# A decoder layer on one core: the first compression product with its weights held in the array and the token blocks streamed, both halves in one matmul

## The chip, the cores and the metric

One Trainium2 chip, one of its cores, one launch. The metric is the device time of the launch in microseconds (us), as the median of the timed runs.

## The reference, cut to what matters

The kernel computes one whole decoder layer: norms, one input projection, three groups of attention-like heads, an output projection, an MLP and a gated embedding. The part at hand is the compression of keys and values in the first head group:

```python
def _compress(x, pos, w1, w2):          # once for keys, once for values
    n_cmp = (S - CMP_BLOCK) // CMP_STRIDE + 1          # 31 blocks of 32 tokens
    ...
    flat = blocks.reshape(B, Hk, n_cmp, CMP_BLOCK * Dh)  # 2 heads, 31 blocks, 2048 values
    return jax.nn.silu(flat @ w1) @ w2                   # w1: 2048 x 256, w2: 256 x 64
```

So `flat @ w1` has 62 rows (2 heads by 31 blocks), 2048 values to sum over and 256 hidden columns, for keys (b = 0) and for values (b = 1).

## The kernel before

Every large product is made in three parts. A float32 operand is split into a high part (a copy in the type fp32r, by ScalarE) and a low part (the rest, a subtraction by VectorE), and `three` issues high by high, high by low and low by high as three matmuls into one PSUM bank. fp32r matmuls are one instruction and one record each; a plain fp32 matmul is one instruction and two records in the profile, except transposes.

The work around the change is an order written out by hand, the list `steps`, which every engine runs through, each doing its part of a step and waiting on semaphores for the others. Weights come as panels of 128 by 2048 from SyncE's DMA queue into `raw`, and are split into `Whi` and `Wlo`, two of each. Step `("gemm", g)` on TensorE uses panel g. Panels 6 to 13 (`H_PANELS`) hold one quarter of `w1` each (1024 columns: four groups m of 128 rows by 256 hidden columns) beside 128 columns of the input projection. In such a step TensorE first makes the four groups of the first compression product, and then one projection job of 24 matmuls with 512 columns. Panels 6 to 9 are for keys, 10 to 13 for values.

Before these steps the step `cmp_im2col` lays the token blocks out in `CT` (62 values for each of 2 times 16 groups m), and `cmp_split` splits them into `Uhi` and `Ulo`, 1984 values a partition, in one instruction on each engine (lines 880 and 1432). The first compression product then takes the token blocks as the weights of the array (124 columns of `uh` or `ul`, of which 62 count and the rest is the next group, which nobody reads) and streams 256 hidden columns:

```python
o = b * 992 + (4 * part + m) * 62
last = three(job_bank(n)[0:124, 0:256], (uh[:, o:o + 124], ul[:, o:o + 124]),
             W(g, m * 256, (m + 1) * 256), part == 0 and m == 0, part == 3 and m == 3)
```

Its result lies in PSUM with the 62 token blocks on partitions. ScalarE copies it to `CHN` (line 856), takes the sigmoid of all of it after the values' part (line 859), VectorE multiplies (step `hidden_gate`, line 1451, ahead of the last gemm step), and then the second product needs it with the hidden columns on partitions: the step `cmp_turn_hidden`, between the last gemm step and the step `nsa`, has four transposes on TensorE (line 1973) and one copy on ScalarE (line 895) into `CH`. `cmp_mlp` (lines 2100 and 2105) is the second product; it stands in `nsa` behind the first scores (line 2014) and the first three-part products of a later job (`spread(0)`).

The scores for the compressed keys (`cmp_scores`, line 2117) come three units later in `nsa`.

Of the kernel before, what the change touches and what calls it, by code (L numbers as in the profile page):

```python
# [16 lines left out]
P = 128  # L17
# [87 lines left out]
def build(nc, xn, xt, wst, gpre, gvec, gpost, pos, w2, ctab, lmask, eye, out):  # L105
# [3 lines left out]
    with ctx:  # L109
# [3 lines left out]
        def sem(name):  # L113
            return ctx.enter_context(nc.semaphore(name))
# [20 lines left out]
        def view(a, n):  # L135
            return arena[:, a:a + n]
# [41 lines left out]
        CT = view(aC, 1984).rearrange("p (b m k n) -> p b m k n", b=2, m=16, k=NKV)  # L178
        CA = view(aC + 2048, 1024).rearrange("p (b k u) -> p b k u", b=2, k=NKV)
# [4 lines left out]
        CHa = aC + 2816  # L184
        CH = view(CHa, 248).rearrange("p (b j n) -> p b j n", b=2, j=2)
# [133 lines left out]
        chT_mm = sem("chT_mm")  # L319
        chT_ev = sem("chT_ev")  # L320
# [44 lines left out]
        jobs = []  # L365
# [8 lines left out]
        def h_job(g, b):  # L374

            jobs.append((g, "H", 0, b, None, CHN[0:2 * NC, b, :], 1.0))

# [36 lines left out]
        def job_bank(n):  # L414

            return PB[BANK[n]]
# [28 lines left out]
        for g in range(14):  # L445
            if g == 13:
                steps.append(("hidden_gate",))
# [32 lines left out]
        steps += [("cmp_turn_hidden",), ("nsa",)]  # L480
# [248 lines left out]
        def _(pool):  # L729
# [8 lines left out]
            for u in (Uhi, Ulo):  # L738
                nc.gpsimd.memset(u[:, 3, 448:512].bitcast(fp32), 0.0).then_inc(z_done, 1)
# [4 lines left out]
            pool.wait_ge(z_done, 6)  # L744
# [3 lines left out]
            pool.wait_ge(z_done, 8)  # L748
# [11 lines left out]
        def _(act):  # L760
# [42 lines left out]
            for step in steps:  # L803
# [37 lines left out]
                elif step[0] == "gemm":  # L841
# [3 lines left out]
                    for n in panel_jobs[step[1]]:  # L845
# [32 lines left out]
                elif step[0] == "cmp_split":  # L878
                    act.wait_ge(ct_done, 1)
                    nc.scalar.activation(Uhi[:, :, :].rearrange("p a t -> p (a t)")[:, 0:1984],  # L880
                                         view(aC, 1984), ACT.Copy).then_inc(ct_hi, 1)
# [5 lines left out]
                elif step[0] == "gates":  # L887
                    act.wait_ge(*evac_of(last_plain(jobs_by[5])))
                    act.wait_ge(*evac_of(last_scaled(jobs_by[5])))
                    act.wait_ge(ct_lo, 1)  # L890
# [305 lines left out]
        def _(dve):  # L1196
# [127 lines left out]
            for step in steps:  # L1324
# [94 lines left out]
                elif step[0] == "level_mm":  # L1419
                    lev = step[1]  # L1420
                    dve.wait_ge(hg_mm, lev + 1)
                    for h in range(2):
                        dve.wait_ge(*((z_done, 5) if lev == 0 else (hg_ev, 2 * (lev - 1) + h + 1)))
# [5 lines left out]
                elif step[0] == "cmp_split":  # L1429
                    dve.wait_ge(ct_hi, 1)  # L1430
                    dve.wait_ge(ct_done, 1)
                    V2.tensor_tensor(Ulo[:, :, :].rearrange("p a t -> p (a t)")[:, 0:1984], view(aC, 1984),
                                     Uhi[:, :, :].rearrange("p a t -> p (a t)")[:, 0:1984].bitcast(fp32),
                                     ALU.subtract).then_inc(ct_lo, 1)
                elif step[0] == "cmp_im2col":
                    dve.wait_ge(cmp_in, 8 * 16)
                    for b in range(2):
                        if b:
                            lo_half(5, 0)
                        for k in range(NKV):  # L1440
                            for mh in range(2):
# [4 lines left out]
                                if b == 1 and k == 1 and mh == 1:  # L1446
                                    ins.then_inc(ct_done, 1)
                elif step[0] == "hidden_gate":
                    chn = CHN[0:2 * NC, :, :].rearrange("p b j -> p (b j)")
                    dve.wait_ge(gate_sig, 3)  # L1450
                    V2.tensor_tensor(chn, chn, CHS[0:2 * NC, :], ALU.mult).then_inc(ch_done, 1)
# [4 lines left out]
                elif step[0] == "nsa":  # L1456
# [15 lines left out]
                    def cmp_keys():  # L1472
                        dve.wait_ge(z_done, 4)
# [339 lines left out]
        def _(pe):  # L1813
# [44 lines left out]
            for step in steps:  # L1858
                if step[0] == "gemm":
# [22 lines left out]
                    if g in H_PANELS:  # L1882
                        b, part = (g - 6) // 4, (g - 6) % 4
                        n = H_JOB[b]
                        if part == 0:
                            pe.wait_ge(ct_lo, 1)
                            pe.wait_ge(z_done, 2)
                            pe.wait_ge(*evac_of(bank_free(n)))
                        uh = Uhi[:, :, :].rearrange("p a t -> p (a t)")
                        ul = Ulo[:, :, :].rearrange("p a t -> p (a t)")  # L1890
# [76 lines left out]
                elif step[0] == "cmp_turn_hidden":  # L1967
                    pe.wait_ge(ch_done, 1)
                    pe.wait_ge(eye_in, 16)
                    pe.wait_ge(rs_done, 1)  # L1970
                    for b in range(2):
                        for j in range(2):
                            last = nc.tensor.transpose(PB[OB][:, (2 * b + j) * 62:(2 * b + j + 1) * 62],
                                                       CHN[0:2 * NC, b, j * P:(j + 1) * P], ident[0:2 * NC, 0:2 * NC])
                    last.then_inc(chT_mm, 1)
# [19 lines left out]
                elif step[0] == "hg_norm":  # L1995
                    pe.wait_ge(hgo_sq, 2)
                    pe.wait_ge(z_done, 8)
                    for j in range(2):
                        mm(PB[6 + j][:, :], ones, SQ[:, j, :], start=True, stop=True).then_inc(ms_mm, 1)
                elif step[0] == "nsa":  # L2000
# [460 lines left out]
```

## Time and profile before

| | |
|---|---|
| median of 3 timed runs | 706.97 us (706.49 to 707.06) |
| span of the profiled execution, first to last instruction | 705.8 us |
| TensorE busy | 699.6 us (99%) |
| VectorE busy | 465.3 us (66%) |
| ScalarE busy | 359.8 us (51%) |
| mean granted TensorE clock | 0.998 |

The page gives the profiled execution's span alone. The timed runs are 0.7 to 1.3 us above it, which is what lies before the first and behind the last instruction, and the difference from one execution to the next. A matmul's record is longer than the step from its start to the next one's start, since matmuls overlap in the array: times on TensorE are to be read from start to start. PEld is the weight load that comes with each matmul.

### The profile page before, as it was taken

Reading aid. Unit: us, or ns where it says so; the run is one execution under the profiler, and the core shown is the slowest. Engines: PE = TensorE matmul, PEld = TensorE weight load, DVE = VectorE, ACT = ScalarE, POOL = GpSimd, SP = SyncE. Lnnn points to the kernel's source line nnn. Section 1 sums busy time; section 2 is a strip of 40 time slices with the busy share of each in tenths; the row PEclk is TensorE's granted clock in tenths of the full one; section 3 lists DMA queues with packets and bytes.
Section 4 is the critical chain, followed back from the end, with each engine's and each line's share of the span. In section 5 each row is a group of like instructions: output and inputs, shape, how many; then the busy total and the mean of one; then the engine's idle time right before and its main releaser. Section 6 shows DMA issues by size and latency. Waiting matters only on the chain.

```text
span 705.8 us, 10032 instructions
## 1 busy us (share of the span) xinstructions
PE 699.6 (99%) x4064; PEld 558.0 (79%) x4064; DVE 465.3 (66%) x693; ACT 359.8 (51%) x561; POOL 12.5 (2%) x21
## 2 busy tenths in 40 slices
PE   9999999999999999999999999999999999999997
PEld 8889888877565657888887888878887888888887
DVE  5599964566766654355479748694669758728744
ACT  6756543655665664339455444543445443245661
POOL 1100000000000000003000000000000000000000
PEclk9999999999999999999999999999999999999999
DMA  9924333330211003911313241134112223223012
GB/s 329 370 87 154 121 120 121 120 127 12 71 61 45 16 2 127 380 60 59 120 32 112 113 162 60 59 120 179 59 60 77 103 90 119 83 98 119 10 61 110
DMA packets 15422, 76.40 MB, mean 108 GB/s; under 512 B 2000, under 2 KB 4080, under 8 KB 7824
## 3 DMA queue, kind: packets, MB, share of 16 engines
q1 hardware_dynamic: 14976, 72.92, 28.6%
q0 software_dynamic: 256, 2.84, 1.1%
q8 instruction: 32, 0.52, 0.3%
q14 instruction: 14, 0.11, 0.1%
q10 hardware_dynamic: 144, 0.00, 0.0%
HBM read 72.61 MB, written 2.10 MB: 106 GB/s over the span
## 4 chain that ended last, share of the span: by engine, by line
PE 94%; DVE 3%; issue 2%; ACT 1%; POOL 0%; DVEq 0%; ACTq 0%; POOLq 0%
PE bank L1818 28%; PE bank L1819 26%; PE bank L1820 26%; PE bank L2014 2%; PE bank L2156 2%; PE bank L2144 2%; PE bank L1942 1%; PE bank L1870 1%; DVE arena L1786 1%; PE bank L2032 1%; PE bank L1992 1%; PE bank L2160 0%; DVE Xlo L1627 0%; PE bank L2117 0%; PE bank L2027 0%
## 5 line engine op out<-in xcount | busy, mean ns | idle before, releaser
L1818 PE MATMUL bank<-Xhi,Whi 128*128 128x512 f32 (+1 forms) x480 | 187.7, 391 | 0.3 <-DVE Xlo L1612 0.3
L1820 PE MATMUL bank<-Xhi,Wlo 128*128 128x512 f32 (+1 forms) x480 | 185.3, 386 | 0.0
L1819 PE MATMUL bank<-Xlo,Whi 128*128 128x512 f32 (+1 forms) x480 | 185.2, 386 | 0.0
L1818 PE MATMUL bank<-Whi,Uhi 128*128 128x512 f32 (+1 forms) x304 | 116.9, 385 | 0.1
L1819 PE MATMUL bank<-Wlo,Uhi 128*128 128x512 f32 (+1 forms) x304 | 114.9, 378 | 0.0
L1820 PE MATMUL bank<-Whi,Ulo 128*128 128x512 f32 (+1 forms) x304 | 114.9, 378 | 0.0
L1818 PEld LDWEIGHTS bank<-Xhi,Whi 128*128 128x128 f32 x480 | 90.1, 188 | 25.1 <-issue 5.5
L1820 PEld LDWEIGHTS bank<-Xhi,Wlo 128*128 128x128 f32 x480 | 90.2, 188 | 18.4
L1819 PEld LDWEIGHTS bank<-Xlo,Whi 128*128 128x128 f32 x480 | 90.2, 188 | 17.0
L772 ACT ACTIVATE Whi<-raw 128x2048 fp32r<-128x2048 f32 x27 | 51.6, 1913 | 54.6 <-PE bank L1820 50.2
L1232 DVE TENSOR_TENSOR Wlo<-arena,Whi 128x2048 fp32r<-128x2048 f32 x20 | 45.7, 2287 | 51.0 <-ACT Whi L780 51.0
L1818 PEld LDWEIGHTS bank<-Whi,Uhi 128*128 128x128 f32 (+1 forms) x304 | 56.9, 187 | 14.2 <-DVE Wlo L1232 2.4
L1820 PEld LDWEIGHTS bank<-Whi,Ulo 128*128 128x128 f32 (+1 forms) x304 | 57.0, 187 | 10.7
L1819 PEld LDWEIGHTS bank<-Wlo,Uhi 128*128 128x128 f32 (+1 forms) x304 | 57.0, 187 | 10.6 <-issue 0.2
L780 ACT ACTIVATE Whi<-arena 128x2048 fp32r<-128x2048 f32 x20 | 38.4, 1919 | 51.5 <-PE bank L1820 51.5
L1206 DVE TENSOR_TENSOR Wlo<-raw,Whi 128x2048 fp32r<-128x2048 f32 x19 | 43.4, 2286 | 23.8 <-ACT Whi L772 23.8
L1232 DVE TENSOR_TENSOR Wlo<-raw,Whi 128x2048 fp32r<-128x2048 f32 x15 | 34.3, 2287 | 29.4 <-ACT Whi L780 29.4
L780 ACT ACTIVATE Whi<-raw 128x2048 fp32r<-128x2048 f32 x15 | 28.7, 1916 | 42.2 <-PE bank L1820 39.3
L981 ACT ACTIVATE arena<-arena 128x512 f32<-128x512 f32 (+3 forms) x56 | 32.1, 577 | 18.1 <-DVE arena L1564 18.1
L788 ACT ACTIVATE arena<-bank 128x512 f32<-128x512 f32 x28 | 16.4, 587 | 36.2 <-PE bank L1820 36.2
L1818 PE MATMUL bank<-Whi,Xhi 128*128 128x512 f32 (+1 forms) x88 | 34.6, 394 | 0.2 <-ACT arena L946 0.2
L1819 PE MATMUL bank<-Wlo,Xhi 128*128 128x512 f32 (+1 forms) x88 | 33.6, 382 | 0.0
(244 smaller groups left out, 893.7 us busy)
## 6 DMA issues: line engine op xcount, KB each, us to landing
raw<-wst SPq DMA_DIRECT2D x42, 1024.0 KB, 4.8
arena<-wst SPq DMA_DIRECT2D x16, 1024.0 KB, 4.8
arena<-ctab POOLq DMA_DIRECT2D x1, 2624.0 KB, 9.4
arena<-xt SPq DMA_DIRECT2D x8, 256.0 KB, 6.2
arena<-xn SPq DMA_DIRECT2D x4, 512.0 KB, 10.0
arena<-xn SPq DMA_DIRECT2D x1, 2048.0 KB, 7.7
out<-arena SPq DMA_DIRECT2D x7, 256.0 KB, 2.0
arena<-gpost SPq DMA_DIRECT2D x2, 512.0 KB, 7.2
```

Source lines behind the costliest of these rows:

```text
L772: nc.scalar.activation(Whi[:, wsl(g), :], raw[:, g % 2, :], ACT.Copy).then_inc(hi_done, 1)
L780: nc.scalar.activation(Whi[:, (n + 1) % 2, :], source, ACT.Copy).then_inc(use_hi, 1)
L788: nc.scalar.activation(U[:, f, :], QB[v % 4][:, :], ACT.Relu).then_inc(f_relu, 1)
L981: nc.scalar.activation(sr, sr, ACT.Exp, bias=mneg[:, n:n + 1], scale=-1.0, accum_out=den[:, n:n + 1]).then_inc(p_exp, 1)
L1206: nc.vector.tensor_tensor(Wlo[:, wsl(g), :], raw[:, g % 2, :], Whi[:, wsl(g), :].bitcast(fp32), ALU.subtract).then_inc(lo_done, 1)
L1232: V2.tensor_tensor(Wlo[:, (n + 1) % 2, :], use_ready(q, name)[1], Whi[:, (n + 1) % 2, :].bitcast(fp32), ALU.subtract).then_inc(use_lo, 1)
L1818: mm(out_ap, w[0], x[0], start=start, stop=False, **kw)
L1819: mm(out_ap, w[0], x[1], start=False, stop=False, **kw)
L1820: return mm(out_ap, w[1], x[0], start=False, stop=stop, **kw)
L2014: mm(PB[2 * (u % 2) + k][:, 0:(i + 1) * P], T[r, Q0 + g, i * P:(i + 1) * P], T[r, (KS, KW)[b], 0:(i + 1) * P], start=True, stop=True).then ...
L2144: last = nc.tensor.transpose(PB[TRB[k]][:, j * P:(j + 1) * P], SR[:, n % (SRD * NKV), j * P:(j + 1) * P], ident)
L2156: last = mm(PB[OB][k * HD:(k + 1) * HD, s * P:SEQ], V[:, (VS, VW)[b], s, k * HD:(k + 1) * HD], PT[:, grp % 2, k, s, s * P:SEQ], start=(b = ...
```

## The change

The roles of the two operands in the first compression product are swapped. The weights `w1` are held in the array, 128 hidden columns at a time (two halves j), and the token blocks are streamed. `cmp_split` now writes high and low parts of a group side by side (`CTS`: 62 high values, then 62 low ones), keys in the tile `Uhi` and values in the tile `Ulo`. One matmul with the high weights and 124 columns makes high by high and high by low next to each other, and one with the low weights and 62 columns makes low by high onto the first. The result has hidden columns on partitions, so the transposes fall away; the two halves of the 124 columns are added by VectorE in a new step `hidden_sum` (where `hidden_gate` stood), ScalarE's sigmoid follows it, and `hidden_gate` moves behind the last gemm step. `cmp_mlp` waits for `hidden_gate` instead of the copy. Two small memsets on GpSimd go.

```diff
+        CTS = [u[:, :, :].rearrange("p a t -> p (a t)")[:, 0:16 * 124].rearrange("p (m s c) -> p m s c", s=2, c=2 * NC)
+               for u in (Uhi, Ulo)]
...
-        CHN = view(aC + 1536, 512).rearrange("p (b j) -> p b j", b=2)
-        CHS = view(aC + 2048, 512)
+        CHN = view(aC + 1536, 496).rearrange("p (b c) -> p b c", b=2)
+        CHR = CHN.rearrange("p b (j s c) -> p (b j) s c", s=2, c=2 * NC)
+        CHS = view(aC + 2048, 248)
...
             if g == 13:
-                steps.append(("hidden_gate",))
+                steps.append(("hidden_sum",))
...
-        steps += [("cmp_turn_hidden",), ("nsa",)]
+        steps += [("hidden_gate",), ("nsa",)]
...
-            for u in (Uhi, Ulo):
-                nc.gpsimd.memset(u[:, 3, 448:512].bitcast(fp32), 0.0).then_inc(z_done, 1)
...
-                        nc.scalar.activation(dst, src[0:2 * NC, 0:256], ACT.Copy).then_inc(job_evac, 1)
+                        nc.scalar.activation(dst, src[:, 0:248], ACT.Copy).then_inc(job_evac, 1)
                         if n == H_JOB[1]:
-                            act.wait_ge(*evac_of(n))
-                            nc.scalar.activation(CHS[0:2 * NC, :], CHN[0:2 * NC, :, :].rearrange("p b j -> p (b j)"),
-                                                 ACT.Sigmoid).then_inc(gate_sig, 1)
+                            act.wait_ge(ch_sum, 1)
+                            nc.scalar.activation(CHS, view(CHa, 248), ACT.Sigmoid).then_inc(gate_sig, 1)
...
-                    nc.scalar.activation(Uhi[:, :, :].rearrange("p a t -> p (a t)")[:, 0:1984],
-                                         view(aC, 1984), ACT.Copy).then_inc(ct_hi, 1)
+                    for b in range(2):
+                        nc.scalar.activation(CTS[b][:, :, 0, :], CTF[:, b], ACT.Copy).then_inc(ct_hi, 1)
...
-                elif step[0] == "cmp_turn_hidden":
-                    act.wait_ge(chT_mm, 1)
-                    nc.scalar.activation(view(CHa, 248), PB[OB][:, 0:248], ACT.Copy).then_inc(chT_ev, 1)
...
+                    for b in range(2):
+                        dve.wait_ge(ct_hi, b + 1)
+                        V2.tensor_tensor(CTS[b][:, :, 1, :], CTF[:, b], CTS[b][:, :, 0, :].bitcast(fp32),
+                                         ALU.subtract).then_inc(ct_lo, 1)
...
+                elif step[0] == "hidden_sum":
+                    dve.wait_ge(*evac_of(H_JOB[1]))
+                    V2.tensor_tensor(CHP, CHR[:, :, 0, :], CHR[:, :, 1, :], ALU.add).then_inc(ch_sum, 1)
                 elif step[0] == "hidden_gate":
-                    chn = CHN[0:2 * NC, :, :].rearrange("p b j -> p (b j)")
                     dve.wait_ge(gate_sig, 3)
-                    V2.tensor_tensor(chn, chn, CHS[0:2 * NC, :], ALU.mult).then_inc(ch_done, 1)
+                    V2.tensor_tensor(view(CHa, 248), view(CHa, 248), CHS, ALU.mult).then_inc(ch_done, 1)
...
                         for m in range(4):
-                            o = b * 992 + (4 * part + m) * 62
-                            last = three(job_bank(n)[0:124, 0:256], (uh[:, o:o + 124], ul[:, o:o + 124]),
-                                         W(g, m * 256, (m + 1) * 256), part == 0 and m == 0, part == 3 and m == 3)
+                            both = CTS[b][:, 4 * part + m].rearrange("p s c -> p (s c)")
+                            for j in range(2):
+                                o, c = m * 256 + j * P, j * 4 * NC
+                                w = W(g, o, o + P)
+                                mm(job_bank(n)[:, c:c + 4 * NC], w[0], both, start=(part == 0 and m == 0 and j == 0),
+                                   stop=False, skip_group_check=True)
+                                last = mm(job_bank(n)[:, c:c + 2 * NC], w[1], both[:, 0:2 * NC], start=False,
+                                          stop=(part == 3 and m == 3 and j == 1), skip_group_check=True)
...
-                elif step[0] == "cmp_turn_hidden":
-                    pe.wait_ge(ch_done, 1)
-                    pe.wait_ge(eye_in, 16)
-                    pe.wait_ge(rs_done, 1)
-                    for b in range(2):
-                        for j in range(2):
-                            last = nc.tensor.transpose(PB[OB][:, (2 * b + j) * 62:(2 * b + j + 1) * 62],
-                                                       CHN[0:2 * NC, b, j * P:(j + 1) * P], ident[0:2 * NC, 0:2 * NC])
-                    last.then_inc(chT_mm, 1)
...
-                        pe.wait_ge(chT_ev, 1)
+                        pe.wait_ge(ch_done, 1)
```

How the instructions stand. On TensorE, the first compression product in the step with panel 6, before; the names are the tile streamed and the tile held, and the shape is that of the result (partitions by columns):

```order
L1818 MATMUL bank<-Whi,Uhi 124x256
L1819 MATMUL bank<-Wlo,Uhi 124x256
L1820 MATMUL bank<-Whi,Ulo 124x256
L1818 MATMUL bank<-Whi,Uhi 124x256
L1819 MATMUL bank<-Wlo,Uhi 124x256
L1820 MATMUL bank<-Whi,Ulo 124x256
```

and after, in the same place:

```order
L1893 MATMUL bank<-Uhi,Whi 128x124
L1895 MATMUL bank<-Uhi,Wlo 128x62
L1893 MATMUL bank<-Uhi,Whi 128x124
L1895 MATMUL bank<-Uhi,Wlo 128x62
L1893 MATMUL bank<-Uhi,Whi 128x124
L1895 MATMUL bank<-Uhi,Wlo 128x62
L1893 MATMUL bank<-Uhi,Whi 128x124
L1895 MATMUL bank<-Uhi,Wlo 128x62
```

These are two of the four groups m: three matmuls of 256 columns a group have become four of 124, 62, 124 and 62.

On TensorE between the last gemm step and the first scores, before:

```order
L1818 MATMUL bank<-Xhi,Whi 128x512
L1819 MATMUL bank<-Xlo,Whi 128x512
L1820 MATMUL bank<-Xhi,Wlo 128x512
L1973 MATMUL bank<-ident_s,arena 128x62 x4
L2014 MATMUL bank<-arena 128x512 x2
L1818 MATMUL bank<-Whi,Xhi 128x512
```

and after:

```order
L1818 MATMUL bank<-Xhi,Whi 128x512
L1819 MATMUL bank<-Xlo,Whi 128x512
L1820 MATMUL bank<-Xhi,Wlo 128x512
L2007 MATMUL bank<-arena 128x512 x2
L1818 MATMUL bank<-Whi,Xhi 128x512
```

The four transposes are gone, and nothing stands in their place.

On VectorE in the same stretch, before (the gate, the last projection job's evacuation, the first scores):

```order
L1206 TENSOR_TENSOR Wlo<-raw,Whi 128x2048
L1451 TENSOR_TENSOR arena<-arena 62x512
L1313 SCALAR_TENSOR_TENSOR arena<-bank,arena 128x512
L1564 ISA arena<-arena,bank 128x512
```

and after:

```order
L1204 TENSOR_TENSOR Wlo<-raw,Whi 128x2048
L1448 TENSOR_TENSOR arena<-arena 128x248
L1311 SCALAR_TENSOR_TENSOR arena<-bank,arena 128x512
L1451 TENSOR_TENSOR arena<-arena 128x248
L1564 ISA arena<-arena,bank 128x512
```

L1448 is the new sum; the gate (L1451 in both) has moved behind the evacuation.

## Rows read from the trace of the kernel before

**Rows 1.** The page: busy time, and the chain that ended last.

```profile
PE 699.6 (99%) x4064; PEld 558.0 (79%) x4064; DVE 465.3 (66%) x693; ACT 359.8 (51%) x561; POOL 12.5 (2%) x21
PE 94%; DVE 3%; issue 2%; ACT 1%; POOL 0%; DVEq 0%; ACTq 0%; POOLq 0%
```

**Rows 2.** TensorE in order of time, panel 7: start us, duration us.

```profile
83.33 0.38 PE L1818 MATMUL bank<-Whi,Uhi 128*124 128x256 f32 x1
83.55 0.28 PE L1819 MATMUL bank<-Wlo,Uhi 128*124 128x256 f32 x1
...
84.73 0.28 PE L1820 MATMUL bank<-Whi,Ulo 128*124 128x256 f32 x1
84.85 0.40 PE L1818 MATMUL bank<-Xhi,Whi 128*128 128x512 f32 x1
```

**Rows 3.** A group of weight loads by form: busy us, mean ns, idle before.

```profile
L1819 PEld LDWEIGHTS bank<-Xlo,Whi 128*128 128x128 f32 x480 | 90.2, 188 | 17.0
```

**Rows 4.** Weight loads in order of time, compressed scores and the job behind.

```profile
157.38 2.87 PEld L2117 LDWEIGHTS bank<-arena 64*128 64x128 f32 x48
160.29 0.19 PEld L1818 LDWEIGHTS bank<-Whi,Xhi 128*128 128x128 f32 x1
160.40 0.19 PEld L1819 LDWEIGHTS bank<-Wlo,Xhi 128*128 128x128 f32 x1
```

**Rows 5.** The source view of line 2117: min, median and max ns, first and last start us.

```profile
L2117 PEld LDWEIGHTS bank<-arena x48: 187/188/188, 157.4 to 160.1; 64*128 64x128 f32 x48
L2117 PE MATMUL bank<-arena x48: 189/273/273, 157.6 to 160.1; 64*128 64x32 f32 x48
```

**Rows 6.** TensorE in order of time from the last gemm step on.

```profile
142.81 0.39 PE L1820 MATMUL bank<-Xhi,Wlo 128*128 128x512 f32 x1
143.13 0.40 PE L1973 MATMUL bank<-ident_s,arena 62*128 62x62 f32 x3
143.31 0.69 PE L2014 MATMUL bank<-arena 64*128 64x512 f32 x1
143.36 0.22 PE L1973 MATMUL bank<-ident_s,arena 62*128 62x62 f32 x1
```

**Rows 7.** VectorE in order of time, same stretch.

```profile
140.58 0.68 DVE L1451 TENSOR_TENSOR arena<-arena 62x512 f32<-62x512 f32 x1
143.23 0.69 DVE L1313 SCALAR_TENSOR_TENSOR arena<-bank,arena 128x512 f32<-128x512 f32 x1 [1.97 <-PE bank L1820]
144.66 0.69 DVE L1564 CUSTOM_DVE_ANT_0 arena<-arena,bank 128x512 f32<-128x512 f32 x1 [0.73 <-PE bank L2014]
```

**Rows 8.** ScalarE in order of time, same stretch.

```profile
138.62 1.28 ACT L859 ACT_TABLE_LOAD   x1
143.62 0.38 ACT L895 ACTIVATE arena<-bank 128x248 f32<-128x248 f32 x1 [3.07 <-PE bank L1973]
143.90 1.91 ACT L772 ACTIVATE Whi<-raw 128x2048 fp32r<-128x2048 f32 x1
```

**Rows 9.** Source view of line 1432, and tile view of Uhi (last row).

```profile
L1432 DVE TENSOR_TENSOR Ulo<-arena,Uhi x1: 2209/2209/2209, 67.5 to 67.5; 128x1984 fp32r<-128x1984 f32 x1
L1818 PEld LDWEIGHTS bank<-Whi,Uhi x32: 182/184/187, 75.2 to 137.1; 128*124 128x124 f32 x32
```

**Rows 10.** Source view of line 1999, plain fp32 matmuls of 512 columns.

```profile
L1999 PE MATMUL bank<-arena x4: 592/592/592, 127.6 to 128.9; 128*128 128x512 f32 x4
```

**Rows 11.** TensorE in order of time behind the compressed scores.

```profile
160.66 0.63 PE L1819 MATMUL bank<-Wlo,Xhi 128*128 128x512 f32 x1
...
164.04 0.40 PE L1818 MATMUL bank<-Whi,Xhi 128*128 128x512 f32 x1
164.27 0.39 PE L1819 MATMUL bank<-Wlo,Xhi 128*128 128x512 f32 x1
```

**Rows 12.** TensorE by stretch: us, busy (instructions), granted clock, DMA share, GB/s.

```profile
157.40:160.30 2.90, 2.90 (x53) 1.00 0.02 4
160.60:163.90 3.30, 3.30 (x9) 0.50 0.00 0
```

More of the change, by code:

```diff
@@ L178, in build @@
         CT = view(aC, 1984).rearrange("p (b m k n) -> p b m k n", b=2, m=16, k=NKV)
+        CTF = view(aC, 1984).rearrange("p (b m c) -> p b m c", b=2, m=16)
+        CTS = [u[:, :, :].rearrange("p a t -> p (a t)")[:, 0:16 * 124].rearrange("p (m s c) -> p m s c", s=2, c=2 * NC)
+               for u in (Uhi, Ulo)]
         CA = view(aC + 2048, 1024).rearrange("p (b k u) -> p b k u", b=2, k=NKV)
         GS = view(aC, 1024)
-        CHN = view(aC + 1536, 512).rearrange("p (b j) -> p b j", b=2)
-        CHS = view(aC + 2048, 512)
+        CHN = view(aC + 1536, 496).rearrange("p (b c) -> p b c", b=2)
+        CHR = CHN.rearrange("p b (j s c) -> p (b j) s c", s=2, c=2 * NC)
+        CHS = view(aC + 2048, 248)
         PC = view(aC + 2048, 768)
         CHa = aC + 2816
+        CHP = view(CHa, 248).rearrange("p (a c) -> p a c", c=2 * NC)
         CH = view(CHa, 248).rearrange("p (b j n) -> p b j n", b=2, j=2)
@@ L318, in build @@
         ch_done = sem("ch_done")
-        chT_mm = sem("chT_mm")
-        chT_ev = sem("chT_ev")
+        ch_sum = sem("ch_sum")
         c2_mm = sem("c2_mm")
@@ L374, in h_job @@
         def h_job(g, b):
-            jobs.append((g, "H", 0, b, None, CHN[0:2 * NC, b, :], 1.0))
+            jobs.append((g, "H", 0, b, None, CHN[:, b, :], 1.0))
         def q_job(g, c, j):
@@ L743, in _ @@
             nc.gpsimd.memset(ones, 0.0).then_inc(z_done, 1)
-            pool.wait_ge(z_done, 6)
+            pool.wait_ge(z_done, 4)
             for h in range(2):
@@ L747, in _ @@
                 nc.gpsimd.memset(ones[half, half], 1.0 / HD).then_inc(z_done, 1)
-            pool.wait_ge(z_done, 8)
+            pool.wait_ge(z_done, 6)
             pool.wait_ge(*evac_of(jobs_by[2] - 1))
@@ L889, in _ @@
                     act.wait_ge(*evac_of(last_scaled(jobs_by[5])))
-                    act.wait_ge(ct_lo, 1)
+                    act.wait_ge(ct_lo, 2)
                     nc.scalar.activation(gates, gates, ACT.Sigmoid).then_inc(gate_sig, 1)
                     nc.scalar.activation(GS, HG.rearrange("p j t -> p (j t)"), ACT.Sigmoid).then_inc(gate_sig, 1)
-                elif step[0] == "cmp_turn_hidden":
-                    act.wait_ge(chT_mm, 1)
-                    nc.scalar.activation(view(CHa, 248), PB[OB][:, 0:248], ACT.Copy).then_inc(chT_ev, 1)
                 elif step[0] == "state_turn":
@@ L1422, in _ @@
                     for h in range(2):
-                        dve.wait_ge(*((z_done, 5) if lev == 0 else (hg_ev, 2 * (lev - 1) + h + 1)))
+                        dve.wait_ge(*((z_done, 3) if lev == 0 else (hg_ev, 2 * (lev - 1) + h + 1)))
                         into, of = AD[:, h], level_banks(lev)[h][:, :].rearrange("p (n t) -> p n t", t=HGC)
@@ L1429, in _ @@
                 elif step[0] == "cmp_split":
-                    dve.wait_ge(ct_hi, 1)
                     dve.wait_ge(ct_done, 1)
-                    V2.tensor_tensor(Ulo[:, :, :].rearrange("p a t -> p (a t)")[:, 0:1984], view(aC, 1984),
-                                     Uhi[:, :, :].rearrange("p a t -> p (a t)")[:, 0:1984].bitcast(fp32),
-                                     ALU.subtract).then_inc(ct_lo, 1)
+                    for b in range(2):
+                        dve.wait_ge(ct_hi, b + 1)
+                        V2.tensor_tensor(CTS[b][:, :, 1, :], CTF[:, b], CTS[b][:, :, 0, :].bitcast(fp32),
+                                         ALU.subtract).then_inc(ct_lo, 1)
                 elif step[0] == "cmp_im2col":
@@ L1472, in cmp_keys @@
                     def cmp_keys():
-                        dve.wait_ge(z_done, 4)
+                        dve.wait_ge(z_done, 2)
                         dve.wait_ge(c2_mm, 1)
@@ L1885, in _ @@
                         if part == 0:
[L1886 to L1887 removed]
+                            pe.wait_ge(ct_lo, b + 1)
                             pe.wait_ge(*evac_of(bank_free(n)))
[L1889 to L1890 removed]
                         for m in range(4):
[L1892 to L1894 removed]
+                            both = CTS[b][:, 4 * part + m].rearrange("p s c -> p (s c)")
[6 more added lines that the diff above has]
+                                          stop=(part == 3 and m == 3 and j == 1), skip_group_check=True)
                         if part == 3:
@@ L1996, in _ @@
                     pe.wait_ge(hgo_sq, 2)
-                    pe.wait_ge(z_done, 8)
+                    pe.wait_ge(z_done, 6)
                     for j in range(2):
```

## The prediction

> **What bounds the kernel now.** I read the page first. TensorE is busy for 699.6 of 705.8 us, no other engine for more than 66%, and the chain that ended last is 94% TensorE [rows 1]. So a change counts by what it adds to or takes from TensorE's stream; what it does on another engine counts only if TensorE comes to wait for it.
>
> Next I read TensorE in order of time in a gemm step of the stretch with the change (75 to 138 us), from start to start. In the step with panel 7, 12 matmuls of 256 columns stand in a row. From the second's start at 83.55 to the next job's first at 84.85 there are 11 steps in 1.30 us, 0.118 us each [rows 2]. 256 columns at 2.4 GHz, the level granted there, are 0.107 us, so these matmuls run at the rate of their streamed columns, and the weight load of each lies behind the matmul before it. The first step of the row takes 0.22 us: behind plain fp32 matmuls the first load is exposed. It will be so after the change too.
>
> **The change part by part.**
>
> *The product.* Before: 2 (keys, values) by 16 groups by 3 = 96 matmuls of 256 columns, 96 x 0.118 = 11.3 us. After: 2 by 16 by 4 = 128 matmuls, half of them with 124 columns, half with 62. The columns fall from 24,576 to 64 x 186 = 11,904, and at 2.4 GHz they are worth only 0.052 and 0.026 us a matmul. But each matmul needs other weights, and the number of loads rises from 96 to 128. So the question is what a load costs when nothing long covers it.
>
> No row has a narrow fp32r matmul, but three rows come near. An fp32r load of 128 columns lasts 188 ns [rows 3]. When two such loads follow each other with nothing to wait for, the second starts 0.11 us behind the first (160.29 and 160.40) [rows 4]. And the compressed scores are a whole series of it: 48 loads of 188 ns, in pairs that go to the two halves of the rows at the same time, each pair with matmuls of 32 columns [rows 5]. Their loads begin over 2.87 - 0.19 = 2.68 us, which over 23 steps between 24 pairs is 0.117; their matmuls start from 157.6 to 160.1, 2.5 us, 0.109 a step [rows 4, 5]. Plain fp32 needs two clocks a column there (0.027 us for 32), so the matmul is short and the series goes at the loads' own rate, 0.109 to 0.117 us. I take 0.112, nearer to the lower end, since the first load of the series waited for the matmuls ahead of it and the single step in rows 4 is 0.11 too. The matmul of 52 ns or 26 ns then lies behind the next load, as the 256 columns now lie over it.
>
> So after: 128 x 0.112 = 14.3 us, against 11.3: **+3.0 us**, with bounds 128 x 0.109 = 14.0 (+2.7) and 128 x 0.117 = 15.0 (+3.7). That half the columns are gone buys nothing.
>
> The Trainium skill speaks against the change in the same way: its page "TensorE: Matmul & The Clock Gate", section "LDWEIGHTS (loading the stationary operand)", gives a load as its columns over 1.2 GHz. For 128 columns that is 107 ns, and the trace agrees within a few ns; by the page alone the sum would be 128 x 0.107 = 13.7 us, +2.4.
>
> *The turn of the hidden block.* TensorE's four transposes start at 143.13, and the first scores' records at 143.31, the last transpose at 143.36 between them [rows 6]. The step from the last projection matmul to a plain fp32 one (142.81 to 143.13, 0.32 us) stays, since the scores are plain fp32 too. Gone is 143.13 to about 143.33: **-0.2 us** (0.18 to 0.3). The scores wait for nothing later than before: their operands were evacuated in earlier steps.
>
> *VectorE around it.* Before, the gate took 0.68 us at 140.58, then the engine was idle for 1.97 us, and again for 0.73 us ahead of the first scores' maximum at 144.66 [rows 7]. After, the sum of 248 columns stands at 140.58. I bound it by the gate's row: 512 columns took 0.68, so about 0.4, at most 0.7. The gate, likewise 0.4, comes behind L1313, from 143.9 to 144.3, inside the idle 0.73 us. Both: nothing. Without that cover the first maximum, and all of VectorE's queue behind it (the two halves of the split of panel 15), would be late by up to 0.4 us; TensorE wants that split some 3 us later.
>
> *ScalarE.* The sigmoid waits for the sum, so it starts at 141.3 at the latest, not 139.9. If its table load (1.28 us [rows 8]) also waits, it ends at 141.3 + 1.28 + 0.6 = 143.2, before VectorE asks for it at 143.9. The copy L895 goes, and with it the wait of 3.07 us; the split of panel 15, at 143.90 before, can start when the last gemm step ends, 0.5 us sooner. TensorE gains nothing from it, as it waits for none of these now: nothing. `cmp_mlp` stands behind some 3 us of other matmuls and wants the gate done at 144.3.
>
> *The split of the blocks.* Two instructions of 992 columns instead of one of 1984, 2.21 us on VectorE at 67.5 before [rows 9]. One more instruction's fixed part is 0.2 us or so on each of the two engines. The product starts at 75.2 [rows 9], over 5 us after the split's end, and VectorE's later splits of panels gain the time that TensorE loses. Nothing; and the two memsets on GpSimd, which is busy for 12.5 us in all [rows 1], are nothing either.
>
> **Sum:** +3.0 - 0.2 = **+2.8 us**. On the profiled execution's span of 705.8 that is 708.6; the timed runs' median lies 1.2 us above that span, so 706.97 + 2.8 = **709.8 us**. Its own range, with the bounds above, is 709.4 to 710.5. Against the 0.2% (1.4 us) that a measurement here can tell from no change, this is slower by twice that.
>
> **The rivals.**
>
> *Narrow fp32r matmuls stream slowly.* A plain fp32 matmul of 512 columns takes two records with 0.43 us from one start to the next (127.6 to 128.9 in three steps) [rows 10], 0.86 us in all, against 0.23 for fp32r at full width (164.04 to 164.27 [rows 11]): nearly four times as long. Every fp32r matmul of this kernel has 256 columns or more, so no row says that a narrow one keeps one clock a column. At four clocks a column, 124 columns are 0.207 + 0.01 us and stand above the load; 62 columns are 0.103 and stay below 0.112. The product takes 64 x (0.217 + 0.112) = 21.1 us: +9.8 - 0.2, **716.6 us**. It begins to matter above two clocks a column (124 at two are 0.103). For it: nothing but the absence of a row. 12%.
>
> *The clock.* Right behind the compressed scores, a stretch of 2.9 us in which TensorE did little but load weights, the granted clock fell to 0.50, that is 1.2 GHz, from 160.6 to 164.0, and eight steps of 512-column matmuls, from 160.66 to 164.04, took 0.42 us each instead of 0.23 [rows 11, 12]: 8 x 0.19 = 1.5, say 1.6 us with the matmul before them. This touches the change twice. The work now comes 2.8 us later against whatever moment the chip decides at; if the fall then does not come, 1.6 us return and the time is **708.2 us**, +1.2 and no difference that can be told. And the changed product is itself a stretch that mostly loads weights, though 1.9 us long and with 124 and 62 columns to a load instead of 32; its longest company is the recurrence's product ahead of panel 11, of 64-column matmuls. If the clock falls behind one of the eight parts, another 1.6 us come on top: **711.4 us**. I give the first 12%, the second 10%. Runs of before within 0.6 us of each other say that the fall is there in each, or in none of the timed ones; so I leave it where it is.
>
> *Loads step faster than in any row here* (the other side). If a load of fp32r weights could start before the matmul ahead has begun, the streamed columns would bound the product. It breaks even when a step takes (11.3 + 0.2) / 128 = 0.090 us. With columns alone, and the 0.011 us a matmul that now stand over 256 columns, it is 64 x (0.052 + 0.026) + 128 x 0.011 = 6.4 us, -4.9 - 0.2: **701.9 us**. Against it: the steps of 0.109 and more with matmuls of 32 columns, and 480 loads of one group with a mean of 188 ns [rows 3]. 6%, 2% of it so near to break-even that it is no change.
>
> The same page of the Trainium skill, section "Back-to-back issue gap", gives about 81 ns for a matmul of 128 columns with its load in a sustained stream. That would be a case of this rival: 128 x 0.081 = 10.4 us, 705.9 us.
>
> **How the numbers follow.** The forecast has 57%; the slow stream 12%, the lost fall of the clock 12%, the added one 10%, the faster loads 6%, and 3% are for something unseen. The range takes in the forecast's bounds and both cases of the clock, 707.7 to 711.9, 79% and part of the unseen; the slow stream at 716.6 and the faster loads stay outside. The forecast's own range is 709.4 to 710.5. Slower: 57 + 12 + 10 + 2 = 81. The same: 12 + 2 + 1 = 15. Faster: 4.
>
> **What would show each step.** In the profile after: within a part, starts of the new matmuls (L1893, L1895) 0.109 to 0.117 us apart, whether 124 or 62 columns; if steps alternate between 0.21 and 0.11, it is the slow stream; if they are under 0.09, the loads are faster. The time from the first matmul of panel 6's part to the last gemm step's end grows by 3.0 us. The scores start 0.32 us behind the last projection matmul. VectorE's first maximum waits for the scores and not for the gate. TensorE waits for nobody that it did not wait for before. The clock falls once, behind the compressed scores. I am wrong if the steps are right and the end is not: then something moved against the clock, or a wait came in where I saw cover.

## The result, and the profile after

The changed kernel takes 709.47 us (median of 5 runs, 708.62 to 709.96), the kernel before, measured beside it, 706.49 us (5 runs, 706.09 to 707.06). The ratio is 1.0038, with a 95% interval of 1.0026 to 1.0051: 3.0 us slower, with 1.8 to 3.6 us as the interval. The forecast was 2.8 us slower, 709.8 us.

The page's line of engines in the profiled execution, whose span is 707.5 us. Against [rows 1], TensorE and its weight loads have each gained about a microsecond of busy time and the other engines next to none. It is not three, since the trace of before holds a stretch at the lower clock that this one lacks (below):

```profile
PE 700.6 (99%) x4092; PEld 558.9 (79%) x4092; DVE 465.4 (66%) x695; ACT 359.6 (51%) x561; POOL 12.4 (2%) x19
```

TensorE in order of time in the step with panel 7 of the changed kernel, start and duration in us. It answers to [rows 2]:

```profile
84.07 0.32 PE L1893 MATMUL bank<-Uhi,Whi 128*128 128x124 f32 x1
84.23 0.25 PE L1895 MATMUL bank<-Uhi,Wlo 128*128 128x62 f32 x1
84.31 0.31 PE L1893 MATMUL bank<-Uhi,Whi 128*128 128x124 f32 x1
84.46 0.24 PE L1895 MATMUL bank<-Uhi,Wlo 128*128 128x62 f32 x1
...
85.80 0.24 PE L1895 MATMUL bank<-Uhi,Wlo 128*128 128x62 f32 x1
85.88 0.48 PE L1818 MATMUL bank<-Xhi,Whi 128*128 128x512 f32 x1
86.19 0.39 PE L1819 MATMUL bank<-Xlo,Whi 128*128 128x512 f32 x1
```

A matmul of 124 columns and one of 62 together take from 84.23 to 84.46: 0.23 us with rounded ends, and from 84.23 to 85.80, seven such pairs, 0.224 us a pair. They are 0.112 us a matmul. The starts alternate between 0.15 and 0.08. That looks at first like a time that goes with the columns, but the weight loads of the same stretch show what sets the pace:

```profile
85.18 0.19 PEld L1893 LDWEIGHTS bank<-Uhi,Whi 128*128 128x128 f32 x1
85.29 0.19 PEld L1895 LDWEIGHTS bank<-Uhi,Wlo 128*128 128x128 f32 x1
85.40 0.19 PEld L1893 LDWEIGHTS bank<-Uhi,Whi 128*128 128x128 f32 x1
85.52 0.19 PEld L1895 LDWEIGHTS bank<-Uhi,Wlo 128*128 128x128 f32 x1
85.63 0.19 PEld L1893 LDWEIGHTS bank<-Uhi,Whi 128*128 128x128 f32 x1
```

Loads start evenly, 0.11 us apart, one behind the other without a gap; the matmuls fit between them. The price of the part shows when it is taken from its first matmul to the second matmul of the projection job, since the load of the job's first one is no longer covered either (0.31 us from 85.88 to 86.19). Before it was 83.33 to 85.08, 1.75 us; now it is 84.07 to 86.19, 2.12 us. The end of it in the trace of before, behind [rows 2]:

```profile
85.08 0.39 PE L1819 MATMUL bank<-Xlo,Whi 128*128 128x512 f32 x1
```

The 0.37 us more, eight times, are 3.0 us. The eight parts differ a little (0.35 to 0.38 us more each), and measured one by one they sum to 2.9.

The turn of the hidden block, answering to [rows 6]; the step before the plain fp32 scores is 0.32 us as it was, and the transposes are gone:

```profile
146.29 0.39 PE L1820 MATMUL bank<-Xhi,Wlo 128*128 128x512 f32 x1
146.61 1.13 PE L2007 MATMUL bank<-arena 64*128 64x512 f32 x4
```

VectorE in the same stretch, answering to [rows 7]:

```profile
143.67 0.41 DVE L1448 TENSOR_TENSOR arena<-arena 128x248 f32<-128x248 f32 x1
146.71 0.69 DVE L1311 SCALAR_TENSOR_TENSOR arena<-bank,arena 128x512 f32<-128x512 f32 x1 [2.63 <-PE bank L1820]
147.32 0.41 DVE L1451 TENSOR_TENSOR arena<-arena 128x248 f32<-128x248 f32 x1
147.88 0.69 DVE L1564 CUSTOM_DVE_ANT_0 arena<-arena,bank 128x512 f32<-128x512 f32 x1 [0.16 <-PE bank L2007]
```

Sum and gate took 0.41 us each, as estimated, and the first maximum still waits for the scores (0.16 us), not for the gate. ScalarE, answering to [rows 8]:

```profile
141.71 1.28 ACT L861 ACT_TABLE_LOAD   x1
144.11 0.41 ACT L861 ACTIVATE arena<-arena 128x248 f32<-128x248 f32 x1 [1.12 <-DVE arena L1448]
```

The table load did not wait for the sum; it ran 2.4 us ahead of the sigmoid.

One thing stands otherwise than in the trace of before. The granted clock, by stretch (us, busy, clock, DMA share, GB/s), behind the compressed scores, answering to [rows 12]:

```profile
160.60:163.40 2.80, 2.80 (x52) 1.00 0.02 7
163.50:167.00 3.50, 3.50 (x18) 1.00 0.00 0
```

The clock did not fall. That is why the two spans differ by 1.7 us and not by 2.8. By the starts of the same matmuls in both traces, the changed kernel is 0.3 us later when the first part begins. It loses 3.1 from there to the end of the last part's job (2.9 in the eight parts and 0.2 between them) and gains 0.2 at the turn and 1.6 by the fall that did not come. The 0.3 ahead of the product is no effect of the change: TensorE waited 0.7 us for VectorE's `Xlo` in the first 14 us, and a second trace of the kernel before (next section) has 1.0 us of this wait. It remained to be shown whether the change has to do with the missing fall.

### The profile page after: what moved, and what is told of

Same layout as the page of the kernel before. It is cut to its first block, busy times and chain, and to the rows that moved or that the text cites. A ratio compares the mean times of both kernels' runs of the same rounds, so it can differ in the third digit from the quotient of the medians.

```text
span 707.5 us, 10085 instructions
## 1 busy us (share of the span) xinstructions
PE 700.6 (99%) x4092; PEld 558.9 (79%) x4092; DVE 465.4 (66%) x695; ACT 359.6 (51%) x561; POOL 12.4 (2%) x19
## 4 chain that ended last, share of the span: by engine, by line
PE 92%; DVE 3%; issue 2%; ACT 1%; DMA 1%; SPq 0%; DVEq 0%; ACTq 0%
PE bank L1818 27%; PE bank L1820 26%; PE bank L1819 26%; PE bank L2007 2%; PE bank L2149 2%; PE bank L2137 2%; PE bank L1893 1%; PE bank L1944 1%; DMA raw<-wst 1%; PE bank L1895 1%; DVE arena L1786 1%; PE bank L2025 1%; PE bank L1985 1%; PE bank L2153 0%; DVE Xlo L1627 0%
## 5 line engine op out<-in xcount | busy, mean ns | idle before, releaser
L1818 PE MATMUL bank<-Whi,Uhi 128*128 128x512 f32 x272 | 106.9, 393 | 0.1
L1819 PE MATMUL bank<-Wlo,Uhi 128*128 128x512 f32 x272 | 105.9, 389 | 0.0
L1820 PE MATMUL bank<-Whi,Ulo 128*128 128x512 f32 x272 | 105.9, 389 | 0.0
L1818 PEld LDWEIGHTS bank<-Whi,Uhi 128*128 128x128 f32 x272 | 51.0, 188 | 13.5 <-DVE Wlo L1230 2.4
L1820 PEld LDWEIGHTS bank<-Whi,Ulo 128*128 128x128 f32 x272 | 51.1, 188 | 10.7
L1819 PEld LDWEIGHTS bank<-Wlo,Uhi 128*128 128x128 f32 x272 | 51.1, 188 | 10.3
L1820 PE MATMUL bank<-Whi,Xlo 128*128 128x512 f32 (+1 forms) x88 | 33.0, 375 | 0.0
```

What stands on the lines that cost most here:

```text
L1818: mm(out_ap, w[0], x[0], start=start, stop=False, **kw)
L1819: mm(out_ap, w[0], x[1], start=False, stop=False, **kw)
L1820: return mm(out_ap, w[1], x[0], start=False, stop=stop, **kw)
```

## The experiments

### The kernel before again, for the clock of its executions

No edit.

> The kernel before, unchanged, for the granted clock of each of its executions. Three theories of the fall behind the compressed scores. (a) It comes in every execution of this kernel, at that place: mean clock 0.998 each time, and all times within 0.6 us. (b) It depends on how the work lies against the moment at which the chip decides, and that moment does not start with the kernel: some executions at 0.998, some at 1.000, those without it 1.5 us shorter in span. (c) As (b), but the moment starts with the kernel: all alike, as in (a).

Measured: ratio to the kernel before 1.0003 (0.9993 to 1.0014), as it must be. Beside its 11 runs stand 26 of the kernel before that were made as comparison for this and the later experiments, on two chips. Of these 37, 22 show a mean clock of 1.000 and a median of 706.33 us (705.91 to 706.87); 11 show 0.998 and a median of 707.94 us (707.40 to 708.71); 4 lie between. Of its own 11 alone, 6 stand at 1.000 and 5 at 0.998. The profiled execution of this same kernel has no fall at the place where [rows 12] show it:

```profile
158.00:161.00 3.00, 3.00 (x52) 1.00 0.02 3
161.00:164.30 3.30, 3.30 (x20) 1.00 0.00 0
```

So what theory (b) says of the executions holds: the fall is a matter of the single execution, and an execution at 0.998 takes 1.6 us longer. The reason that (b) gives for it was not tested. Where the fall lies is known from the profiled executions alone; of the others only the mean clock is on record, and 0.998 is what one such fall makes of it. The execution that was profiled for the prediction was one of the rarer kind. A timed run is 1.8 us longer than its span, which also follows from these runs (705.0 and 706.87 for the profiled one).

### Twelve more matmuls ahead of the scores

```diff
+                            for _ in range(4 if g == 12 else 0):
+                                three(bank[:, :], W(g, c, c + P), X(0, slice(0, SEQ)), True, True)
                             for k in range(KT):
```

> The kernel before with 12 more matmuls of 512 columns (four times the first group of panel 12's projection job, results thrown away), at full load, 2.7 us ahead of the compressed scores. All theories: +2.7 us on TensorE up to there. If the clock's decision starts with the kernel and the fall was lost in the changed kernel because its work came 2.9 us later, the fall is lost here too in every execution: 706.5 + 2.7 - 1.5 = 707.7 us, mean clock 1.000. If the decision is not tied to the kernel, the clocks scatter as they do in the kernel before, and the time is 706.5 + 2.7 = 709.2 us. If the changed product's own loads, not the place, had to do with the lost fall, all executions show 0.998 and 709.2 us.

Measured: 708.97 us (708.80 to 709.50), ratio 1.0034 (1.0022 to 1.0047), and a mean clock of 1.000 in all 5 runs. Against the 706.33 us of executions of the kernel before with that clock it is +2.6, the work that was added. The time is near the 709.2 us of the expectation's second branch, but the clocks are those of the first, whose 707.7 us is missed: it took 1.5 us off a base that for the most part has no fall to lose. That no fall was seen in 5 runs, where the kernel before has one in about three in ten, would happen by chance in one case of six (0.7 to the fifth is 0.17), so whether the place of the work changes the odds stays open.

### Twice the columns for every second matmul

```diff
-                                mm(job_bank(n)[:, c:c + 4 * NC], w[0], both, start=...
+                                mm(job_bank(n)[:, c:c + 8 * NC], w[0], pair, start=...
```

`pair` is the 248 columns of two neighbouring groups; the second half j goes to column 248 of the bank.

> The changed kernel, but each matmul with the high weights streams 248 columns (its own group and the neighbour's) in place of 124. Its result holds sums of other groups too. The weight loads stay as they are, 128. Theory of the loads (a step of 0.112 us for each load, whatever is streamed below it): 248 columns at 2.4 GHz are 0.103 us and stay below the step, so no change, 709.5 us within 0.6 us, and the product's 128 steps still sum to 14.3 us. Theory of the columns: 64 x 124 / 2.4 = +3.3 us, 712.8 us. Theory of a slow narrow stream (more than one clock a column below 256): also clearly slower, over +3 us.

Measured: 709.37 us (709.09 to 710.73), ratio 1.0043 (1.0030 to 1.0055); the three runs with a clock of 1.000 have a median of 709.18, against 709.51 for the changed kernel. 7,936 columns more are streamed at next to no cost: the timed runs show none, and the eight parts in the trace take 0.2 us more in all. TensorE in order of time:

```profile
85.28 0.36 PE L1894 MATMUL bank<-Uhi,Whi 128*128 128x248 f32 x1
85.48 0.19 PE L1896 MATMUL bank<-Uhi,Wlo 128*128 128x62 f32 x1
85.50 0.36 PE L1894 MATMUL bank<-Uhi,Whi 128*128 128x248 f32 x1
```

The pair takes 0.22 us here, as with 124 columns; only the way it is divided has changed. The theory of the columns wanted 3.3 us more, and a slow stream of four clocks a column would have taken 0.2 us for the 124 columns alone and twice that for these 248. Both are out.

### Half the columns for every second matmul

```diff
-                                mm(job_bank(n)[:, c:c + 4 * NC], w[0], both, start=...
+                                mm(job_bank(n)[:, c:c + 2 * NC], w[0], both[:, 0:2 * NC], start=...
```

> The changed kernel, but the matmuls with the high weights stream only the 62 high values, so the product of high weights by low values is left out. 128 loads as before this edit. Theory of the loads: no change from the changed kernel, 709.4 us within 0.6 us, and in the trace the weight loads still start 0.1115 us apart. Theory of the columns: 64 x 62 / 2.4 = -1.65 us, 707.8 us. Theory of a slow narrow stream at four clocks a column: -6.6 us.

Measured: 712.43 us (709.11 to 712.95), ratio 1.0063 (1.0044 to 1.0083). This is slower than the changed kernel, which none of the theories said, though a third of the product's columns is gone. The weight loads are where the theory of the loads puts them, 0.11 us apart:

```profile
84.80 0.19 PEld L1893 LDWEIGHTS bank<-Uhi,Whi 128*128 128x128 f32 x1
84.91 0.19 PEld L1895 LDWEIGHTS bank<-Uhi,Wlo 128*128 128x128 f32 x1
85.02 0.19 PEld L1893 LDWEIGHTS bank<-Uhi,Whi 128*128 128x128 f32 x1
```

What came in is the clock. Four of the six runs show a mean of 0.995, and the one run at 0.999 takes 709.11 us, the time that the loads alone give. The trace shows two falls, the known one behind the compressed scores and another one 40 us sooner. The stretches around both:

```profile
117.00:121.00 4.00, 3.82 (x91) 1.00 0.74 262
121.00:125.00 4.00, 4.00 (x57) 1.00 0.02 4
125.50:128.80 3.30, 3.30 (x9) 0.50 0.00 0
...
166.50:169.70 3.20, 3.20 (x9) 0.50 0.00 0
```

Ahead of the one at 125.5 TensorE had the recurrence's products of 64 columns (line 1985) and then, from 123.38, the part with panel 11 with 62 columns to each load:

```profile
119.87 3.58 PE L1985 MATMUL bank<-arena 64*64 64x64 f32 x56 [0.18 <-PE bank L1976]
123.38 0.30 PE L1893 MATMUL bank<-Ulo,Whi 128*128 128x62 f32 x1
```

This is the place that the rival of the clock named for the changed kernel. There, with 124 and 62 columns, neither of its two traces has a fall, and 9 of its 10 executions stand at 0.999 or 1.000; where the tenth, at 0.998, has its fall is not on record. That the fewer columns brought the second fall about is argued from this, not shown: one trace has it, and three more runs have the same mean of 0.995, which is what two falls make.

### Half the columns held

```diff
-                                mm(job_bank(n)[:, c:c + 4 * NC], w[0], both, start=...
+                                mm(job_bank(n)[0:HD, c:c + 4 * NC], w[0][:, 0:HD], both, start=...
...
-                                last = mm(job_bank(n)[:, c:c + 2 * NC], w[1], both[:, 0:2 * NC], start=False,
+                                last = mm(job_bank(n)[0:HD, c:c + 2 * NC], w[1][:, 0:HD], both[:, 0:2 * NC], start=False,
```

> The changed kernel, but each of its 128 matmuls of the product holds only the first 64 of its 128 hidden columns; the other half of the hidden columns is left out (stale values stand there). Matmuls, streamed columns and loads stay as many. Theory of the loads, with a load's time going by the columns held: 64 columns at 1.2 GHz are 0.053 us, so the 124 streamed columns (0.052 + 0.011) bound every other step: 64 x (0.063 + 0.056) = 7.6 us in place of 14.3, -6.7 us, 702.8 us. A rival with a fixed cost of 0.11 us for each load or each matmul, whatever it holds: no change, 709.4 us.

Measured: 703.47 us (702.29 to 704.35), ratio 0.9950 (0.9936 to 0.9964). Three runs show a clock of 0.998 and a median of 704.22; the two at 1.000 took 702.78 and 702.84 us, 6.7 us below the changed kernel's 709.51. TensorE and its loads in order of time (two views):

```profile
83.48 0.25 PE L1893 MATMUL bank<-Uhi,Whi 128*64 128x124 f32 x1
83.57 0.20 PE L1895 MATMUL bank<-Uhi,Wlo 128*64 128x62 f32 x1
83.60 0.25 PE L1893 MATMUL bank<-Uhi,Whi 128*64 128x124 f32 x1
```

```profile
83.86 0.14 PEld L1895 LDWEIGHTS bank<-Uhi,Wlo 128*64 128x64 f32 x1
83.92 0.14 PEld L1893 LDWEIGHTS bank<-Uhi,Whi 128*64 128x64 f32 x1
83.98 0.14 PEld L1895 LDWEIGHTS bank<-Uhi,Wlo 128*64 128x64 f32 x1
```

With as many matmuls, as many loads and as many streamed columns, a pair now takes 0.118 us (the median over the trace) instead of 0.224. The load's time goes by the columns it holds, and it was what the product paid for. A fixed cost of 0.11 us a matmul or a load is out. The edit also halves the partitions of the result, but a larger result cost next to nothing in the run with twice the columns. Whether the loads or the streamed 124 columns set the pace at 0.118 us a pair is not told apart here. The run also says how fast a narrow stream is: 124 and 62 columns in 0.118 us are at most about 1.5 clocks a column at 2.4 GHz.

### The changed kernel again

No edit.

> The changed kernel unchanged, for its comparison on the same chip with the two above, and for the clock of its executions. If the fall of the clock behind the compressed scores is a matter of chance there as in the kernel before (where about one execution in three has it), some of these show a mean clock of 0.998 and stand 1.5 us above the others; the others stand at 709.3 us, 3.0 us above executions of the kernel before without the fall.

Measured: 709.69 us (709.27 to 710.74), ratio 1.0040 (1.0027 to 1.0054), which repeats the result. One run of five shows 0.998 and 710.74 us. Over both sets, 8 of 10 runs stand at a clock of 1.000, with a median of 709.51 us. Against the kernel before's 706.33 at the same clock that is +3.2 us.

### A version that holds the token blocks, both halves at once

```diff
-                            for j in range(2):
-                                o, c = m * 256 + j * P, j * 4 * NC
-                                w = W(g, o, o + P)
...
+                            w = W(g, m * 256, (m + 1) * 256)
+                            mm(job_bank(n)[0:4 * NC, 0:256], both, w[0], start=(part == 0 and m == 0),
+                               stop=False, skip_group_check=True)
+                            last = mm(job_bank(n)[0:2 * NC, 0:256], both[:, 0:2 * NC], w[1], start=False,
+                                      stop=(part == 3 and m == 3), skip_group_check=True)
...
+                            last = mm(PB[OB][:, (2 * b + j) * 62:(2 * b + j + 1) * 62],
+                                      CHN[0:4 * NC, b, j * P:(j + 1) * P], two_eyes[0:4 * NC, :], start=True, stop=True)
```

`two_eyes` is two identities of 62 on top of each other, added by GpSimd out of the identity that is there anyway. ScalarE takes the sigmoid from the bank, and VectorE multiplies it with the bank into `CH`.

> A version that should beat both: the new layout of the split blocks (62 high and 62 low values side by side), but held in the array as in the kernel before, with 256 hidden columns streamed. High weights go past all 124 columns, low weights past the 62 high ones: two matmuls of 256 columns a group, 64 in all. The low part's sum then lies on partitions 62 to 123, and one plain fp32 matmul with two identities on top of each other turns and adds at once (four in place of the four transposes); sigmoid and gate come behind it. Theory of the loads: 64 x 0.118 = 7.6 us in place of 11.3 in the kernel before, -3.8 us, and some 0.3 us more at the turn: 706.5 - 3.5 = 703.0 us. A rival: sigmoid and gate now stand between the turn and the second product and make TensorE or VectorE wait, up to 1 us: 704.0 us. By columns alone it would be the same, since they too fall by a third (-3.4 us).

Measured: 703.58 us (703.01 to 704.77), ratio 0.9959 (0.9945 to 0.9973), 2.9 us faster than the kernel before and 6 us faster than the changed one. TensorE in the step with panel 7, then at the turn:

```profile
83.76 0.28 PE L1891 MATMUL bank<-Wlo,Uhi 128*62 128x256 f32 x1
83.88 0.28 PE L1889 MATMUL bank<-Whi,Uhi 128*124 128x256 f32 x1
83.99 0.28 PE L1891 MATMUL bank<-Wlo,Uhi 128*62 128x256 f32 x1
```

```profile
139.72 0.39 PE L1818 MATMUL bank<-Xhi,Wlo 128*128 128x512 f32 x1
139.95 1.00 PE L1971 MATMUL bank<-arena 124*128 124x62 f32 x8
140.88 0.70 PE L2012 MATMUL bank<-arena 64*128 64x512 f32 x2
```

The 64 matmuls go at 0.117 us a step, 0.23 us a pair, and save 32 x 0.118 = 3.8 us against the kernel before. The turn with a sum costs 139.95 to 140.88, 0.93 us, where the transposes cost 0.2; I had put 0.3 more and it is 0.7 more. These are plain fp32 matmuls, eight records that each hold 128 columns and stream 62, and they too go at the pace of the loads: 8 x 0.112 = 0.90. That is where 0.4 us of the expected gain went. At the same clock the version is 2.8 us faster than the kernel before (703.52 against 706.33), 0.7 less than expected. The other 0.3 are not in the changed stretch: from the first part to the scores the trace is 3.1 us shorter than the second one of the kernel before (3.8 less 0.7), and behind the scores the two run alike. They are within what executions of one kernel differ by. TensorE waited for no new partner there.

## Why the prediction was right

**The bound.** TensorE set the end before and after, and all the time that was lost lies in its own stream. No engine that was given work made it wait: its only wait that the first trace of before lacks is the one for `Xlo` in the first 14 us, which the second has too.

**The product.** Predicted +3.0 us with steps of 0.112 us. Measured: 0.112 a step, 0.37 us a part, +2.9 over the eight parts one by one. From the first matmul of panel 6's part to the last matmul of the last gemm step, the stretch that the prediction named, it is +3.1. That the pace is the loads' was read from the compressed scores and a single step [rows 4, 5]; the runs with twice and with half of the streamed columns, and with half of the held ones, showed it. The middle of the range was right because the first step in the series of [rows 4, 5] was indeed not part of the pace: it took 0.21 us between two pairs of loads, and the other 22 took 0.112 each. One reading was off without changing the sum: the prediction had the exposed load at the first step of each part, 0.22 us before and so after too. After, the first step is 0.16 us, like the others of its kind, and the load that shows is that of the job behind (0.31 us for its first step against 0.23).

**The turn.** Predicted -0.2; the starts of the scores moved by 0.18 against the last projection matmul.

**The edits costed at nothing.** Splitting the blocks in two instructions cost 0.1 us or less more on either engine, where 0.2 was put. Sum and gate took 0.41 us each, inside VectorE's idle time; 0.16 us of it is left ahead of the first maximum. The table load does not wait for what the sigmoid waits for, so that chain had more room than the sum assumed.

**The rivals.** The slow narrow stream is out (124 columns fit into a pair of 0.224 us, and 248 do as well; with 64 columns held, 124 and 62 fit into 0.118). Loads that step faster than in any row are out for loads of 128 columns. The added fall of the clock did not come in the changed kernel's two traces, but it did, at the very place, in the variant with 62 columns a load; the forecast gave it 10%.

**The step that was wrong** is the one on the clock: "Runs of before within 0.6 us of each other say that the fall is there in each, or in none of the timed ones; so I leave it where it is." The kernel before has a mean clock of 0.998 in 11 of 37 executions, and none of the three runs reaches the 707.40 us of the fastest of these, so a full fall was most likely in none of them; 706.97 and 707.06 lie a little above the 22 without any. It did no harm to the forecast, since I added the change to the median of timed runs and not to the span of an execution with the fall. Had I taken 705.8 plus the fixed 1.8 us as the base, the forecast would have been 710.4. For the same reason the statement that timed runs lie 1.2 us above the span was a mixture: it is 1.8 us for each single run.

The difference to the forecast, 709.8 against 709.47, is within what executions differ by, and partly luck: the base came out 0.5 us lower (706.49 for 706.97) and the change 0.2 us larger. At the same clock the change is +3.2 us where I forecast +2.8. The traces give +3.1 and -0.2, so 0.1 to 0.2 us of this lies in the changed stretch, between the parts. The start of the kernel alone, up to 13 us, differs by up to 0.9 us between executions of this same kernel, so the rest can't be put down to a step.

Whether the changed kernel has a fall more seldom than the kernel before (1 in 10 against 11 in 37) is not settled.

## What to carry to other kernels

Count weight loads, not only streamed columns. In these traces an fp32r matmul costs the longer of two things, its streamed columns (0.118 us for 256, 0.227 for 512) and its load (0.112 us for 128 columns held), so a load costs nearly as much as 256 streamed columns. Swapping operands so that the narrow side is streamed made the loads the bound here, though the streamed columns were halved. When high and low parts of an operand are to share a pass, put them side by side on the side that is held, where 62 or 124 held columns made no difference to a step with 256 streamed (0.117 us in the last version), and look at how the two halves are then added.

Before a difference of a few tenths of a percent is explained, look at the granted clock of every run: one profile may show a fall that most executions don't have.

## What the runs showed of the hardware that I had not expected

In the changed product loads follow each other at 0.112 us for 128 columns held and at 0.059 us for 64, while their records last 186 to 192 and 133 to 140 ns: the records overlap, and their length is not their price.

The granted clock went from 2.4 to 1.2 GHz for over 3 us behind stretches in which TensorE mostly loaded weights with few columns to stream: behind the compressed scores (32 columns a load) in one of the two traces of the kernel before, whose mean clock of 0.998 stands in 11 of its 37 executions, and behind 64-column products followed by 62 columns a load in the variant that streams less. That variant streams a quarter of what the one with 248 columns does in the same matmuls, and is 3 us slower (712.43 against 709.37). The Trainium skill's page "TensorE: Matmul & The Clock Gate" says, in the section "What's actually happening", that the same kernel starts with a different number of matmuls at the low clock from run to run. The traces agree: of the 34 matmuls at the start of the kernel before (line 1870), the steps go from 0.21 to 0.11 us behind 27 of them in one execution and behind 21 in the other. Deep inside the kernel the same place differs as well, at 0.50 in the one and at 1.00 in the other.
